# A hybrid streaming encoder step: the five transfers that clear the slot table move from GpSimd's queue, during the dense layer's up projection, to SyncE's queue, behind the qkv weights

## The chip, the cores and the metric

The kernel runs on one core of one Trainium2 chip. The metric is the time of one execution on the device in microseconds (us), as the median of several runs. Engines are named as in the profile: PE is TensorE (matmul), PEld its weight load, DVE VectorE, ACT ScalarE, POOL GpSimd, SP SyncE. SP computes nothing here: it issues DMA transfers from HBM to on-chip memory and waits on semaphores.

## The reference

One step of an encoder with two layers, in 32-bit floats: 256 rows of a new stream and 64 rows of a running one (320 tokens, model width 1024).

```python
for l in range(DEPTH):                       # DEPTH = 2
    if l % 2 == 0:
        mixer = even_mixer(...)              # chunked gMLP gate || HGRN2 recurrence, one output projection
    else:
        mixer = swa(attn_qkv(h, pos, attn_w_in, ...)) @ attn_w_out   # sliding window attention
    x = x + mixer
    x = x + cross_attn(rms_norm(x), memory keys, memory values, ...)
    if l % 2 == 0:
        x = x + (silu(h @ ffn_w1) * (h @ ffn_w3)) @ ffn_w2           # dense, D_FF = 2816
    else:
        logits = h @ router                                          # top 2 of 8 experts
        for e in range(8):
            x = x + gate_full[:, e] * swiglu(h, moe_w1[e], moe_w3[e], moe_w2[e])
```

What matters for this case is the first dense layer (`ffn_w1`, `ffn_w3`, `ffn_w2`), the attention of the second layer that follows it (`attn_w_in` makes q, k and v; `attn_w_out` is its output projection) and the mixture of experts at the end.

## The kernel before, in words

**Stages.** The instructions of each engine are written out by hand, with semaphores between the engines. In order of time in the profile: the even layer's mixer and its cross-attention (to 337 us), the dense layer's up projection (337 to 501), its down projection (501 to 579), the qkv projection and the attention of the odd layer (579 to 709), its output projection and cross-attention (to 805), and the eight experts (from 831 to the end).

**Up projection.** The 2816 columns of `ffn_w1` and `ffn_w3` are worked in 22 tiles of 128 columns, two per turn of a loop of 11 turns. For tile `(i, s)` SP loads two blocks of 512 KB, one of each matrix, into the raw buffer `W13[s]` (`load_w13`, L641), in runs of 128 floats. ACT writes a high part of it (`w13_high`, L1758), DVE the low part, raw minus high (`w13_low`, L2256); PE multiplies with both (`ffn_tile`, L1211, 48 matmuls of 320 columns for one tile). There is one raw buffer for each `s`, so SP may load the next tile into `W13[s]` only when DVE has made the low part of the last one:

```python
with sp.Fori(1, 11) as i:
    for s in range(2):
        sp.wait_ge(sg("w13_low"), 2 * i + s - 1)
        load_w13(i, s)
```

The parts that ACT and DVE write are single for each `s` too: ACT waits until PE has used the last ones (`w13_used`).

**The units behind it.** After the dense layer SP loads seven units of 2 MB each through three ring buffers (`load_unit`, L619): `qkv0`, `qkv1`, `qkv2` (numbers `FIRST` to `FIRST + 2`), `ao0`, `ao1`, `xq1`, `xo1`. Each waits for the last use of the buffer that it writes over; for `ao0` that is the last matmul with `qkv0`. PE multiplies the first block of 128 tokens with `qkv0`, then `qkv1`, then `qkv2` (L1245), then the same for the next block. ACT and DVE split `ao0` and `ao1` into `ao_tile` (L1514, L2020) for the output projection.

**The slot table.** `slots` is an HBM tensor of 25 blocks of 128 rows of 1024 floats. Each token's normed row is scattered into its two experts' blocks (L851, after 825 us), and each expert's block is read back (L855). Rows that get no token must hold zeros, so the table is cleared first: POOL sets the 128 x 128 tile `zeros` (it lies over `prow`) to 0 (L804), and issues five transfers of 2560 KB (L808), each from `zeros`, read over and over in runs of 128 floats. POOL waits after each for its landing. Behind them POOL clears the last rows of `total` (L811) and the table `marks` (L813 to L817), and then goes on with the sums of squares of the third norm (L788). Those start when ACT has made the squares, after the down projection.

Of the kernel before, what the change touches and what calls it, by code (L numbers as in the profile page):

```python
# [36 lines left out]
P = 128  # L37
# [60 lines left out]
def build(nc, a):  # L98
# [10 lines left out]
    def sg(name):  # L109

        if name not in named:
            named[name] = ctx.enter_context(nc.semaphore(name))
        return named[name]
# [20 lines left out]
    def split(ap, k):  # L134
        return ap.rearrange("p (k n) -> p k n", k=k)
# [177 lines left out]
    zeros = prow  # L313
# [3 lines left out]
    slots = nc.dram_tensor("slots", [(PASSES + 1) * P, D], F32, kind="Internal").ap()  # L317
# [207 lines left out]
    def full(eng, key):  # L525

        b, n = use[key]
        eng.wait_ge(bank_full[b], n + 1)
        return bank[b]

    def read(eng, key):

        b, n = use[key]
        eng.wait_ge(bank_free[b], n + 1)
# [9 lines left out]
    FIRST = 14  # L544
# [8 lines left out]
    def unit_slot(n):  # L553
        return (n if n < FIRST else n - FIRST) % 3
# [14 lines left out]
    def unit_source(name):  # L569
        even = {"u": 0, "v": 512, "q": 1024, "f": 1536, "i": 2048, "g": 2560}  # L570
        if name in even:
            return cols(a["even_w_in"][0], even[name])
        kind, n = name[:-1], int(name[-1])
        if kind == "k":
            return cols(a["xattn_w_k"][n], 0)
        if kind == "v":
            return cols(a["xattn_w_v"][n], 0)
        if kind == "xq":
            return cols(a["xattn_w_q"][n], 0)
        if kind == "xo":  # L580
            return a["xattn_w_o"][n].rearrange("(k p) n -> p k n", p=P)
        return cols({"wo": a["even_w_out"], "qkv": a["attn_w_in"], "ao": a["attn_w_out"]}[kind][0], 512 * n)
# [27 lines left out]
    def _(sp):  # L610
# [5 lines left out]
        def load_unit(n):  # L616
            name = UNITS[n]
            k = 4 if name[:2] == "xo" else KC
            sp.dma_start(split(RING[unit_slot(n)], k), unit_source(name)).then_inc(sg(f"ring_full{unit_slot(n)}"), 16)  # L619

        load_unit(0)
        rows = lambda x: x.rearrange("l (k p) -> (l k) p", p=P)
# [39 lines left out]
        for n in range(FIRST, len(UNITS)):  # L662
            if n == FIRST:
                sp.wait_ge(sg("w2_low"), 16)
            elif n < FIRST + 3:
                sp.wait_ge(sg(f"w2_used{FIRST + 2 - n}"), 9)
            else:
                full(sp, LAST_USE[UNITS[n - 3]])
            load_unit(n)


        def load_part(e, n, u):
# [39 lines left out]
    def _(pool):  # L712
# [90 lines left out]
        pool.wait_ge(sg("rope_tables"), 12)  # L803
        pool.memset(zeros, 0.0).then_inc(sg("zeros_set"), 1)  # L804
        pool.wait_ge(sg("zeros_set"), 1)
        for n in range(5):
            rows = slots[n * 5 * P:(n + 1) * 5 * P]
            pool.dma_start(rows.rearrange("(p r) (q n) -> p (r q) n", p=P, n=P),  # L808
                           zeros.unsqueeze(1).broadcast_to([P, rows.shape[0] // 16, P])).then_inc(sg("slots_cleared"), 16)
            pool.wait_ge(sg("slots_cleared"), 16 * n + 16)  # L810
        pool.dma_start(total[T:T + P].rearrange("r (q n) -> r q n", n=P), zeros.unsqueeze(1).broadcast_to([P, D // P, P])) \  # L811
            .then_inc(sg("total_set"), 16)
        pool.memset(mark_none, 0.0).then_inc(sg("zeros_set"), 1)  # L813
# [29 lines left out]
        for b, (t0, n) in enumerate(BLOCKS):  # L843
            for k in range(2):
                pool.indirect_dma_start(marks, bass.IndirectOffsetOnAxis(row_at[0:n, k, b:b + 1].bitcast(I32), 0),
                                        mark[0:n, b, k], None).then_inc(sg("marked"), 16)
        for b, (t0, n) in enumerate(BLOCKS):
            for k in range(2):
                read(pool, ("hnat", b, k))
            for k in range(2):  # L850
                pool.indirect_dma_start(slots, bass.IndirectOffsetOnAxis(row_at[0:n, k, b:b + 1].bitcast(I32), 0),  # L851
                                        hnat[0:n, b], None).then_inc(sg("scattered"), 16)
# [1840 lines left out]
```

## Time and profile before

| | |
|---|---|
| Median of 3 runs | 1600.83 us (1600.18 to 1605.65) |
| Span of the profiled execution | 1604.3 us (its time outside the span is not given) |
| PE busy | 1524.2 us, 95% of the span |
| PEld / DVE / ACT / POOL busy | 1261.7 / 1072.4 / 881.1 / 149.3 us |
| DMA | 393.13 MB, of which 26.28 MB written to HBM |
| Chain that ended last | PE 76%, DVE 4%, DMA 4%, ACT 3% of the span |

The span is that of one execution with the profiler on; the median is of separate runs. Busy time says how long an engine had an instruction in it. The chain that ended last is followed back from the last instruction, at each step to what released it; work on it sets the time. In rows by line, "idle before" is the time that the engine stood still ahead of those instructions, with what ended it. A DMA's "landing" is counted from its issue to the last byte. PEclk is the granted TensorE clock as a share of its upper level of 2.4 GHz (0.5 is 1.2 GHz).

### The profile page before, as it was taken

The page shows a single profiled execution, that of the slowest core. Times are in us where ns is not written, and L with a number is a line of the kernel's source. Part 1 is how long each engine was busy: PE and PEld are TensorE (multiplying, and loading weights), DVE is VectorE, ACT ScalarE, POOL GpSimd, SP SyncE. Part 2 cuts the span into 40 slices and gives each one's busy share as a digit, 9 for nine tenths or more (in the row PEclk, how much of TensorE's full clock was granted, in tenths as well). Part 3 has the DMA queues.
Part 4 walks back from the last instruction along what each step waited for, and adds up shares of the span by engine and source line. Part 5 has one row for each costly group of instructions (what it writes and reads, how often), then busy time and mean ns, then how long its engine had stood idle before and what let it go on. Part 6 is the DMA issues. An engine that isn't in the chain of part 4 may idle for free.

```text
span 1604.3 us, 22107 instructions
## 1 busy us (share of the span) xinstructions
PE 1524.2 (95%) x7941; PEld 1261.7 (79%) x7941; DVE 1072.4 (67%) x1032; ACT 881.1 (55%) x978; POOL 149.3 (9%) x163
## 2 busy tenths in 40 slices
PE   6999999889999999999999999999999999999995
PEld 4997557689999964578888888888888888888884
DVE  4667323555454416656448888888888888888984
ACT  3454113543333233445447777777777777777773
POOL 2012002121000011001140010100001000000100
PEclk9999999999999999999879999999999999999998
DMA  8432323269853441201099999999999999999991
GB/s 263 164 114 86 131 69 132 60 196 300 248 148 118 144 157 53 106 11 53 4 396 396 388 384 389 375 389 380 373 388 359 390 360 389 389 365 388 360 341 47
DMA packets 218432, 393.13 MB, mean 245 GB/s; under 512 B 11507, under 2 KB 84806, under 8 KB 218342
## 3 DMA queue, kind: packets, MB, share of 16 engines
q1 hardware_dynamic: 208646, 359.48, 62.6%
q0 software_dynamic: 9728, 32.91, 6.9%
q8 instruction: 33, 0.54, 0.1%
q14 instruction: 25, 0.20, 0.0%
HBM read 367.38 MB, written 26.28 MB: 245 GB/s over the span
## 4 chain that ended last, share of the span: by engine, by line
PE 76%; DVE 4%; DMA 4%; ACT 3%; issue 2%; SPq 0%; DVEq 0%; POOL 0%; POOLq 0%; ACTq 0%
PE bank L1437 27%; PE bank L1455 14%; PE bank L1211 5%; PE bank L944 5%; PE bank L1232 4%; PE bank L1047 4%; DMA view<-in_ffn_w 4%; PE bank L1245 3%; PE bank L1441 3%; PE bank L929 2%; PE bank L920 2%; PE bank L1465 1%; DVE ffn_w L2256 1%; ACT part L1911 1%; PE bank L1406 1%
## 5 line engine op out<-in xcount | busy, mean ns | idle before, releaser
L2571 DVE TENSOR_TENSOR part<-view,part 128x2048 fp32r<-128x2048 f32 x264 | 604.5, 2291 | 86.4 <-ACT part L1911 86.0
L1911 ACT ACTIVATE part<-view 128x2048 fp32r<-128x2048 f32 x264 | 506.4, 1918 | 133.6 <-PE bank L1437 84.3
L1437 PE MATMUL bank<-part,xg 128*128 128x512 f32 x1920 | 451.7, 392 | 0.7 <-DVE view L2646 0.7
L1437 PEld LDWEIGHTS bank<-part,xg 128*128 128x128 f32 x1920 | 359.3, 189 | 75.0 <-issue 0.8
L1455 PE MATMUL bank<-part,hidT 128*128 128x512 f32 x1056 | 248.0, 390 | 6.8 <-DVE hidT L2608 6.6
L1455 PEld LDWEIGHTS bank<-part,hidT 128*128 128x128 f32 x1056 | 197.6, 188 | 49.2 <-DVE part L2571 8.1
L1211 PE MATMUL bank<-hT,ffn_w 128*128 128x320 f32 x1056 | 156.9, 310 | 9.4 <-DVE ffn_w L2256 6.7
L1211 PEld LDWEIGHTS bank<-hT,ffn_w 128*128 128x128 f32 x1056 | 155.0, 188 | 11.1 <-DVE ffn_w L2256 8.0
L944 PE MATMUL bank<-h,e_tile 128*128 128x320 f32 x576 | 88.7, 314 | 7.0 <-DVE e_tile L2020 3.7
L944 PEld LDWEIGHTS bank<-h,e_tile 128*128 128x128 f32 x576 | 85.7, 190 | 9.8 <-DVE e_tile L2020 4.8
L2256 DVE TENSOR_TENSOR ffn_w<-view,ffn_w 128x2048 fp32r<-128x2048 f32 x22 | 50.4, 2293 | 51.6 <-ACT ffn_w L1758 51.6
L1232 PE MATMUL bank<-gT,ffn_w 128*128 128x320 f32 x528 | 77.6, 309 | 0.0
L1232 PEld LDWEIGHTS bank<-gT,ffn_w 128*128 128x128 f32 x528 | 77.5, 188 | 0.0
L920 PE MATMUL bank<-view,view 128*128 128x128 f32 (+4 forms) x345 | 47.3, 290 | 24.1 <-DMA view<-in_x_sample 10.4
L920 PEld LDWEIGHTS bank<-view,view 128*128 128x128 f32 (+4 forms) x345 | 38.9, 140 | 38.0 <-issue 20.7
L1245 PE MATMUL bank<-view,view 128*128 128x512 f32 (+1 forms) x144 | 66.3, 599 | 1.1 <-DMA view<-in_attn_w_in 1.1
L1758 ACT ACTIVATE ffn_w<-view 128x2048 fp32r<-128x2048 f32 x22 | 42.1, 1914 | 45.1 <-DMA view<-in_ffn_w 27.8
L788 POOL TENSOR_TENSOR view<-view 128x320 f32<-128x320 f32 x35 | 34.2, 977 | 338.7 <-ACT view L1534 338.0
L1047 PE MATMUL bank<-view,view 128*128 128x512 f32 x128 | 59.7, 616 | 1.3 <-DVE view L2173 1.3
L1941 ACT ACTIVATE hidT<-bank 128x512 fp32r<-128x512 f32 (+1 forms) x48 | 27.0, 563 | 59.5 <-PE bank L1465 59.5
L861 POOL DMA_DIRECT2D view<-marks x8 | 4.3, 536 | 566.2 <-DVE view L2602 566.2
L2020 DVE TENSOR_TENSOR e_tile<-view,e_tile 128x1024 fp32r<-128x1024 f32 x24 | 31.1, 1297 | 35.1 <-ACT e_tile L1514 35.1
(304 smaller groups left out, 1616.1 us busy)
## 6 DMA issues: line engine op xcount, KB each, us to landing
view<-in_moe_w SPq DMA_DIRECT2D x528, 512.0 KB, 8.0
view<-in_ffn_w SPq DMA_DIRECT2D x44, 512.0 KB, 6.8
slots<-view POOLq DMA_DIRECT2D x5, 2560.0 KB, 14.5
view<-in_even_w_in SPq DMA_DIRECT2D x6, 2048.0 KB, 10.8
view<-in_ffn_w SPq DMA_DIRECT2D x8, 1408.0 KB, 6.2
view<-in_attn_w_in SPq DMA_DIRECT2D x3, 2048.0 KB, 7.8
view<-in_xattn_w_k SPq DMA_DIRECT2D x2, 2048.0 KB, 10.5
view<-in_xattn_w_v SPq DMA_DIRECT2D x2, 2048.0 KB, 8.6
```

What stands on the lines that cost most here:

```text
L920: ins = nc.tensor.transpose(out[0:n, at:at + rows], x, ident[0:rows, 0:rows])
L944: ins = mm(out[:, 0:T], w[j][:, k], rhs, start=k == 0 and n == 0, stop=k == kc - 1 and n == 2)
L1047: ins = mm(out, hT[:, k, c * P:(c + 1) * P], w[:, k], start=k == 0, stop=k == KC - 1)
L1211: ins = mm(bank[2 * s + w][:, 0:T], w_parts[s][y][:, at:at + P], hT_parts[x][:, k], start=k == 0 and n == 0, stop=k == KC - 1 and n == 2)
L1232: ins = mm(bank[4 + 2 * q + t][:, 0:T], w_parts[t][y][:, k * P:(k + 1) * P], gT[x][:, 11 * s + k], start=s == 0 and k == 0 and n == 0, sto ...
L1245: ins = mm(out[0:n, :], hT[:, k, t0:t0 + n], w[:, k], start=k == 0, stop=k == KC - 1)
L1437: ins = mm(H[g][w], xg[x][:, at], part[u % 3][r][:, (2 * c + w) * 512:(2 * c + w + 1) * 512], start=begin and n == 0, stop=done and n == 2)
L1441: ins = mm(bank[7], xg[x][:, at], part[u % 3][r][:, c * 512:(c + 1) * 512], start=begin and n == 0, stop=done and n == 2)
L1455: ins = mm(Y[half], hidT[x][:, 2 * t + c], split(part[u % 3][r], 2)[:, c, half * 512:(half + 1) * 512], start=g == 0 and t == 0 and c == 0 ...
L1911: A(part[u % 3][0], RAW[u % DEEP], ACT.Copy).then_inc(sg("split_hi"), 1)
L2256: V.tensor_tensor(w_parts[s][1], W13[s], w_parts[s][0].bitcast(F32), ALU.subtract).then_inc(sg("w13_low"), 1)
L2571: V.tensor_tensor(part[u % 3][1], RAW[u % DEEP], part[u % 3][0].bitcast(F32), ALU.subtract).then_inc(sg("split_lo"), 1)
```

## The change

The five transfers leave POOL's program, with POOL's wait behind each. SP issues them, back to back and with no wait between them, right after it has issued the load of `qkv2`; it waits for `zeros_set` first. POOL waits for all five (`slots_cleared` at 80) just ahead of the scatters into `slots`. Sizes, source and destination of each transfer stay as they were.

```diff
@@ -667,6 +667,12 @@
             else:
                 full(sp, LAST_USE[UNITS[n - 3]])
             load_unit(n)
+            if n == FIRST + 2:
+                sp.wait_ge(sg("zeros_set"), 1)
+                for q in range(5):
+                    rows = slots[q * 5 * P:(q + 1) * 5 * P]
+                    sp.dma_start(rows.rearrange("(p r) (q n) -> p (r q) n", p=P, n=P),
+                                 zeros.unsqueeze(1).broadcast_to([P, rows.shape[0] // 16, P])).then_inc(sg("slots_cleared"), 16)
@@ -803,11 +809,6 @@
         pool.wait_ge(sg("rope_tables"), 12)
         pool.memset(zeros, 0.0).then_inc(sg("zeros_set"), 1)
         pool.wait_ge(sg("zeros_set"), 1)
-        for n in range(5):
-            rows = slots[n * 5 * P:(n + 1) * 5 * P]
-            pool.dma_start(rows.rearrange("(p r) (q n) -> p (r q) n", p=P, n=P),
-                           zeros.unsqueeze(1).broadcast_to([P, rows.shape[0] // 16, P])).then_inc(sg("slots_cleared"), 16)
-            pool.wait_ge(sg("slots_cleared"), 16 * n + 16)
         pool.dma_start(total[T:T + P].rearrange("r (q n) -> r q n", n=P), zeros.unsqueeze(1).broadcast_to([P, D // P, P])) \
             .then_inc(sg("total_set"), 16)
         pool.memset(mark_none, 0.0).then_inc(sg("zeros_set"), 1)
@@ -844,6 +845,7 @@
             for k in range(2):
                 pool.indirect_dma_start(marks, bass.IndirectOffsetOnAxis(row_at[0:n, k, b:b + 1].bitcast(I32), 0),
                                         mark[0:n, b, k], None).then_inc(sg("marked"), 16)
+        pool.wait_ge(sg("slots_cleared"), 80)
         for b, (t0, n) in enumerate(BLOCKS):
             for k in range(2):
                 read(pool, ("hnat", b, k))
```

SP's queue from the qkv weights to the first expert weights, in the changed kernel (`view_68`, `view_69` and `view_70` are the three ring buffers, `view_50` is `zeros`, L674 the new issue):

```order
L619 DMA view_68<-in_attn_w_in 128x8x512 [waits w2_low]
L619 DMA view_69<-in_attn_w_in 128x8x512 [waits w2_used1]
L619 DMA view_70<-in_attn_w_in 128x8x512 [waits w2_used0]
L674 DMA slots<-view_50 5120x1x128 [waits zeros_set]
L674 DMA slots<-view_50 5120x1x128 x4
L619 DMA view_68<-in_attn_w_out 128x8x512 [waits bank_full0]
L619 DMA view_69<-in_attn_w_out 128x8x512 [waits bank_full1]
```

The five stand between the third load of `attn_w_in` and the first of `attn_w_out`; before, those two loads followed each other.

POOL's program from the sums of squares ahead of the clearing to those behind it (`view_96` is their running sum, `view_64` holds what `marks` is set to), before the change:

```order
L788 TENSOR_TENSOR view_96<-view_96 128x320 [waits sq_sum,sq_ready] x6
L804 MEMSET view_50 128x128 [waits rope_tables]
L808 DMA slots<-view_50 5120x1x128 [waits zeros_set]
L808 DMA slots<-view_50 5120x1x128 [waits slots_cleared] x4
L811 DMA total<-view_50 1024x1x128 [waits slots_cleared]
L813 MEMSET view_64 128x100
L815 CAST view_64<-view_49 128x25 [waits zeros_set]
L817 DMA marks<-view_64 128x100 [waits zeros_set]
L788 TENSOR_TENSOR view_96<-view_96 128x320 [waits sq_ready,marks_cleared]
```

And the same stretch in the changed kernel:

```order
L794 TENSOR_TENSOR view_96<-view_96 128x320 [waits sq_sum,sq_ready] x6
L810 MEMSET view_50 128x128 [waits rope_tables]
L812 DMA total<-view_50 1024x1x128 [waits zeros_set]
L814 MEMSET view_64 128x100
L816 CAST view_64<-view_49 128x25 [waits zeros_set]
L818 DMA marks<-view_64 128x100 [waits zeros_set]
L794 TENSOR_TENSOR view_96<-view_96 128x320 [waits sq_ready,marks_cleared]
```

The five issues are gone, and the transfer to `total` follows the memset of `zeros` at once.

## Rows read from the trace of the kernel before

**Rows 1.** The page: chain by engine and by line; groups of the up projection's engines.

```profile
PE 76%; DVE 4%; DMA 4%; ACT 3%; issue 2%; SPq 0%; DVEq 0%; POOL 0%; POOLq 0%; ACTq 0%
...
L1211 PEld LDWEIGHTS bank<-hT,ffn_w 128*128 128x128 f32 x1056 | 155.0, 188 | 11.1 <-DVE ffn_w L2256 8.0
...
L1758 ACT ACTIVATE ffn_w<-view 128x2048 fp32r<-128x2048 f32 x22 | 42.1, 1914 | 45.1 <-DMA view<-in_ffn_w 27.8
```

**Rows 2.** PE in order of time, 316 to 440: start, us, instructions, idle before.

```profile
341.54 18.01 PE L1211 MATMUL bank<-hT,ffn_w 128*128 128x320 f32 x120
362.09 14.35 PE L1211 MATMUL bank<-hT,ffn_w 128*128 128x320 f32 x96 [2.54 <-DVE ffn_w L2256]
...
408.60 14.36 PE L1211 MATMUL bank<-hT,ffn_w 128*128 128x320 f32 x96 [1.21 <-DVE ffn_w L2256]
```

**Rows 3.** Chain that ended last: two turns of the up projection, and the stretch behind them.

```profile
343.29 14.48 DMA view<-in_ffn_w
...
378.06 10.66 DMA view<-in_ffn_w
...
388.74 1.92 ACT ffn_w L1758
...
390.68 2.30 DVE ffn_w L2256
...
423.67 77.71 PE bank L1211 x528
```

**Rows 4.** The line of the up projection's loads, 337 to 424: issue ns min/median/max, landing.

```profile
L641 SPq DMA_DIRECT2D view<-in_ffn_w x22: 372/1526/3468, 336.3 to 423.8; - x22
...
DMA to landing us min/median/max: 4.0/9.0/14.5
```

**Rows 5.** The same line, 424 to 500.

```profile
L641 SPq DMA_DIRECT2D view<-in_ffn_w x18: 373/455/541, 423.8 to 478.2; - x18
...
DMA to landing us min/median/max: 3.8/4.6/5.3
```

**Rows 6.** The tile slots: the clears on POOL; and their row among the DMA issues.

```profile
L808 POOL DMA_DIRECT2D slots<-view x5: 1911/1911/1955, 340.0 to 400.5; - x5
...
slots<-view POOLq DMA_DIRECT2D x5, 2560.0 KB, 14.5
```

**Rows 7.** Stretches: from:to, length, busy by engine (instructions), PEclk, DMA share, GB/s.

```profile
337.00:424.00 87.00, 79.66 (x532) 78.19 (x533) 39.29 (x45) 32.25 (x36) 13.45 (x12) 1.00 1.05 305
...
581.00:593.00 12.00, 12.00 (x34) 5.75 (x33) 0.00 (x0) 1.55 (x6) 0.86 (x1) 1.00 0.90 336
593.00:634.00 41.00, 41.00 (x125) 18.88 (x125) 17.93 (x20) 9.32 (x28) 6.82 (x4) 1.00 0.00 1
```

**Rows 8.** The qkv weights: SP's issues, their landing, and PE's matmuls with them.

```profile
L619 SPq DMA_DIRECT2D view<-in_attn_w_in x3: 379/379/1567, 572.3 to 579.3; - x3
...
DMA to landing us min/median/max: 7.6/7.8/12.8
...
578.85 1.99 SPq L619 DMA_DIRECT2D view<-in_attn_w_in  x2
...
587.56 14.00 PE L1245 MATMUL bank<-view,view 128*128 128x512 f32 x32
```

**Rows 9.** The output projection's weights: SP's issues, ACT's first split of them.

```profile
634.18 12.13 SPq L619 DMA_DIRECT2D view<-in_attn_w_out  x2
...
699.18 1.05 ACT L1514 ACTIVATE ao_tile<-view 128x1024 fp32r<-128x1024 f32 x1
```

**Rows 10.** POOL in order of time: behind the clears, and the first scatter into slots.

```profile
573.82 6.04 POOL L788 TENSOR_TENSOR view<-view 128x320 f32<-128x320 f32 x6 [155.12 <-ACT view L1534]
...
825.42 0.96 POOL L851 DMA_INDIRECT slots<-view,view  x1 [0.30 <-issue]
```

**Rows 11.** Stretches with a lowered clock (columns as in rows 7).

```profile
763.00:766.00 3.00, 3.00 (x12) 1.90 (x11) 1.61 (x3) 1.54 (x2) 0.00 (x0) 0.52 0.00 0
766.00:769.00 3.00, 3.00 (x20) 2.33 (x19) 1.99 (x5) 0.00 (x0) 0.00 (x0) 0.91 0.00 0
```

## The prediction

> **What bounds the kernel now.** I read the chain that ended last first. PE holds 76% of the span, DMA 4% [rows 1], so a change to transfers counts only where the chain leaves PE for a load. The page's groups say where that is: the up projection's weight loads of PE (L1211) stood 8.0 us behind DVE's split, and ACT's split ahead of DVE stood 27.8 us behind the landing of `in_ffn_w` [rows 1]. PE in order of time then shows that this lies in one stretch. From the 120 matmuls at 341.54 us on there are four groups of 96, two tiles each, and a gap on `ffn_w` ahead of each group [rows 2]; a fifth ends at 423.67, and from there 528 matmuls, eleven tiles, run through in 77.71 us [rows 3]. The clears on POOL's queue start at 340.0, the last is issued at 400.5, and their landing takes 14.5 us each [rows 6]. So the gaps and the clears cover the same stretch.
>
> The chain shows one turn of that loop: a load of 10.66 us, ACT 1.92, DVE 2.30, which sum to 14.88 [rows 3]. The turns themselves are (408.60 - 362.09) / 3 = 15.50 us long [rows 2], so 0.62 goes to issue and semaphores. PE has less work than that: a matmul takes 77.71 / 528 = 0.1472 us [rows 3], two tiles 96 x 0.1472 = 14.13. The loop runs at the pace of a load, by 1.4 us a turn, and by more in the first turn, whose load took 14.48 [rows 3].
>
> **What the removal gives.** From 341.54 to 423.67 are 82.13 us. In them PE does 120 + 4 x 96 = 504 matmuls [rows 2], which at 0.1472 are 74.18. The difference, **7.95 us**, is the stall; PE's weight loads count the same by another way, 8.0 [rows 1].
>
> Does it all go? What is late next is read from the same line once the clears are over. Beside them the loads landed in 4.0 to 14.5 us, median 9.0, and SP's issues took up to 3468 ns [rows 4]; behind them 3.8 to 5.3, median 4.6, with issues of 541 ns at most [rows 5]. With 5.3 a turn is 5.3 + 1.92 + 2.30 + 0.62 = 10.1 us, and 14.13 covers it with 4.0 to spare: PE sets the pace. What stays on POOL's queue moves up to 340: the transfer to `total`, a fifth of one clear in size (1024 runs against 5120), and the small one to `marks`. One clear beside it made the first load 14.48 - 5.3 = 9.2 longer; a fifth of that is 1.8, less than the 4.0. I take 7.95 for this part. Below it the bound is 0, if something else holds the loop; above, nothing more is to be had, since PE then never stands still there.
>
> **What the five issues cost on SP.** They are put behind the load of `qkv2`, and the DMA engines move 336 GB/s from 581 to 593 for `qkv1` and `qkv2`, then nothing until 634 [rows 7]. Two things can be hit.
>
> First, `qkv2` itself. The three loads landed after 7.6, 7.8 and 12.8 us [rows 8]. `qkv1`, issued at 578.85, must be the 7.8, because PE starts with it at 587.56, ahead of 578.85 + 12.8 [rows 8]. `qkv2`, issued at 579.3, then lands at 592.1. PE wants it after the 16 matmuls with `qkv1`, at 587.56 + 7.00 = 594.56, so 2.5 us are spare. A transfer behind a load on the same queue is in the trace: `qkv1`, with `qkv2` 0.4 us behind it, took 7.8, `qkv0`, with nothing behind it for 6 us, 7.6. That gives a cost of 0.2, inside the spare 2.5. The other end is what the clears did from another queue: 4.6 became 9.0 [rows 4, 5]. At that factor `qkv2` takes 25.0, lands at 604.3 and is 9.8 late. I take **0**, since the row with the same queue is the nearer one, and keep 9.8 for the range.
>
> The Trainium skill speaks to both ends. "DMA: Bandwidth & Descriptors", section "Issuing engines are not separate DMA queues", says that transfers from any engine run on the same 16 DMA engines and interleave; by that alone the crowding would only move from the `ffn` loads to `qkv2`, and the sum would be +1.9. Its section "Queues, rings and completion order" says that a DMA engine takes turns between queues but consumes one queue in order; by that the clears start behind `qkv2` and the sum stays -7.95. The doubling with two queues and the 0.2 with one agree with the second; no run here yet shows a store behind a load.
>
> Second, what SP issues next: `ao0` at 634.18 [rows 9], in the same queue behind 5 x 2.62 = 13.1 MB. At the 305 GB/s of clears and loads together [rows 7] they need 43 us, at one per 14.5 us [rows 6] 72.5. Counted from 593 they end at 636 to 666. If SP is held in its issues, it is free by then too. `ao0` lands 7.6 us later (`qkv0`'s landing, same size), at 674 at the latest, and ACT first wants it at 699.18 [rows 9]. The cost is **0**, with 25 us of cover. The loads behind it are wanted later still.
>
> **What POOL gains and pays.** Five issues of 1.9 us [rows 6] and their waits leave it; its next work waits for ACT until 573.82 anyway [rows 10], so this gives 0. The new wait stands ahead of the scatter at 825.42 [rows 10], some 160 us after the latest landing: 0.
>
> **The sum.** -7.95 + 0 + 0. On the profiled execution that is a span of 1604.3 - 7.95 = 1596.3; its time outside the span is not given, and the span lies 3.5 above the median of 1600.83. I carry the difference over: 1600.83 - 7.95 = **1592.9 us**. What can be told from no change is about 0.5%, 8.0 us, so the border of "faster" is 1592.8, and the forecast sits on it.
>
> **Rivals.**
> - *`qkv2` is late.* The engines go through the clears unevenly, and stores crowd the tail of the load. Against it stands the 0.2 above; for it, that no row shows a store there. Halfway to the upper end it is 4.9 late: 1597.8; at the end 1602.7. Chance 0.12.
> - *Slower: the clears hold up `ao0`.* They now stand in the queue that feeds the attention. It decides when they run past 699.18 - 7.6 = 691.6, that is 98.6 us, or under 133 GB/s. At 29 us each, twice the measured landing, they end at 738, `ao0` lands at 745.6, 46.4 late: 1592.9 + 46.4 = 1639. Against it: even beside the loads and with a wait after each they made 2.62 MB in 14.5 us, 181 GB/s. Chance 0.07.
> - *The change does nothing for PE.* If the loop had another reason for its pace, 1600.8. Against it stand the 77.71 us without a gap as soon as the clears are over. Chance 0.04.
> - *The clock falls elsewhere.* Behind the dense layer the granted clock drops to 1.2 GHz in places, as at 763 to 769, where it is 0.52 and then 0.91 of the upper level [rows 11]: some 3.4 us at the lower one. What comes earlier by 8 us may meet one such stretch less or more; each is worth up to half of it, 1.7 us, two of them 3.4. Fewer: 1589.5 to 1591.2, chance 0.10. More: 1594.6 to 1596.3, chance 0.09. The Trainium skill, "TensorE: Matmul & The Clock Gate", section "Part 1: The HAM clock gate", says that the monitor runs freely and is not reset by the kernel, so such places differ from run to run. No run here shows that yet; by it this case hangs on chance, not on the change.
>
> **How the numbers follow.** The forecast itself has 0.58; half of it lies on either side of 1592.8, 0.30 below and 0.28 above. Faster: 0.30 + 0.10 = 0.40. Same: 0.28 + 0.09 + 0.12 + 0.04 = 0.53. Slower: 0.07. The range goes from 1589.0, just under two cold stretches fewer, to 1600.0, which takes in most of the late `qkv2`. It leaves out the slow case (0.07), no effect (0.04), the worst of `qkv2` (0.03) and a little at the lower end (0.03).
>
> **What would show it.** Right: no gap on `ffn_w` in PE's order of time and eleven turns at 14.1 us; loads of `in_ffn_w` at 4 to 6 us throughout; PE with `qkv2` straight behind `qkv1`; the five clears landed by 670; ACT's first `ao_tile` about 8 us earlier and not behind a DMA. Wrong: PE waiting for `in_attn_w_in` a second time, ACT waiting for `in_attn_w_out`, or PE still stopping on `ffn_w` with short loads.

## The result, and the profile after

The changed kernel took 1594.19 us in the median of 13 runs (1588.18 to 1601.01), the kernel before 1603.93 in 13 (1598.46 to 1613.69). The ratio is 0.9932, with an interval of 0.9913 to 0.9952: faster by 0.68%. The forecast was 1592.9. Two later comparisons gave 0.9944 [0.9921, 0.9966] and 0.9954 [0.9932, 0.9977].

The page of the changed kernel, chain by engine and by line, then the groups of the up projection (busy us, mean ns, idle before):

```profile
PE 80%; DVE 4%; ACT 3%; issue 2%; DMA 1%; DVEq 0%; POOL 0%; POOLq 0%; ACTq 0%
...
L1213 PE MATMUL bank<-hT,ffn_w 128*128 128x320 f32 x1056 | 158.3, 313 | 2.6 <-DVE view L2052 2.6
...
L1760 ACT ACTIVATE ffn_w<-view 128x2048 fp32r<-128x2048 f32 x22 | 42.1, 1913 | 36.7 <-PE bank L1213 36.7
```

DMA fell from 4% of the chain [rows 1] to 1%. ACT's split stood 27.8 us behind loads; now it stands only behind PE, and nothing of PE's idle time is put down to `ffn_w`. The 2.6 us left belong to the norm ahead of the stage, as before.

PE in order of time, 316 to 440, which answers to [rows 2], and the chain that ended last:

```profile
336.44 6.56 PE L1213 MATMUL bank<-hT,ffn_w 128*128 128x320 f32 x24 [2.64 <-DVE view L2052]
...
343.14 97.05 PE L1213 MATMUL bank<-hT,ffn_w 128*128 128x320 f32 x659
```

```profile
343.54 151.35 PE bank L1213 x1032
...
494.89 67.77 PE bank L1234 x462
...
702.59 21.28 PE bank L946 x144
...
807.61 8.51 PE bank L1408 x48
...
818.06 19.33 PE bank L1439 x72
```

The five gaps are gone: 1032 matmuls run without a break, at 14.1 us for two tiles, as forecast. The first 24 took 6.56 us, where they took 3.78 before, because the clock was low just there: PEclk was 0.50 from 336 to 340, and 1.00 in the kernel before from 337 to 341. The profiles below show that this differs from run to run, in both kernels.

The up projection's loads (answering to [rows 4, 5]), the qkv loads [rows 8], the clears on SP, and the loads of `attn_w_out`, each with issue times in ns and the landing in us:

```profile
L641 SPq DMA_DIRECT2D view<-in_ffn_w x44: 368/532/1846, 290.5 to 471.7; - x44
...
DMA to landing us min/median/max: 3.9/5.2/8.4
```

```profile
L619 SPq DMA_DIRECT2D view<-in_attn_w_in x3: 378/379/1641, 565.8 to 572.8; - x3
...
DMA to landing us min/median/max: 7.7/8.0/13.0
```

```profile
L674 SPq DMA_DIRECT2D slots<-view x5: 2235/9046/14280, 574.5 to 608.1; - x5
...
DMA to landing us min/median/max: 18.8/21.3/25.1
```

```profile
L619 SPq DMA_DIRECT2D view<-in_attn_w_out x2: 374/376/378, 627.8 to 639.6; - x2
...
DMA to landing us min/median/max: 7.6/7.8/8.0
```

`qkv2`, with 13.1 MB of stores behind it, landed after 13.0 us; it was 12.8. It arrived at 572.8 + 13.0 = 585.8, and PE wanted it 7.0 us after the start of the second row here:

```profile
573.57 7.13 PE L1247 MATMUL bank<-view,view 128*128 128x512 f32 x16 [1.24 <-DMA view<-in_attn_w_in]
...
581.18 14.00 PE L1247 MATMUL bank<-view,view 128*128 128x512 f32 x32
```

at 588.2: 2.4 us spare. The stretches behind it (from:to, length, busy by engine, PEclk, DMA share, GB/s) show PE without an idle moment beside a full DMA. The DMA engines then fall idle near 635:

```profile
587.00:628.00 41.00, 41.00 (x125) 18.87 (x124) 18.30 (x20) 9.32 (x28) 7.21 (x4) 1.00 1.00 300
...
632.00:636.00 4.00, 4.00 (x20) 1.50 (x20) 2.90 (x12) 1.69 (x10) 0.00 (x0) 1.00 0.74 283
636.00:640.00 4.00, 4.00 (x24) 1.94 (x22) 2.94 (x11) 1.76 (x7) 0.00 (x0) 1.00 0.00 0
```

That end is the landing of `ao0`, the first of the two loads of `attn_w_out` (627.8 + 8.0 at most). The clears were done earlier, by 608.1 + 25.1 = 633.2 at the latest. The trace's packets give both ends of them: the last packet of `qkv2` ends at 585.4, the first of the clears starts at 584.9, and their last ends at 629.1. So the clears did stand behind `qkv2`.

ACT's first split of `ao_tile` waits for no DMA:

```profile
692.86 1.05 ACT L1516 ACTIVATE ao_tile<-view 128x1024 fp32r<-128x1024 f32 x1
```

**Where the 11.9 us between the two profiled spans lie** (1604.3 and 1592.4), by the same piece of PE's chain in both:

| Piece begins | before | after | difference | its change |
|---|---|---|---|---|
| up projection, first matmul | 337.63 | 336.44 | -1.2 | -1.2 |
| down projection | 501.38 | 494.89 | -6.5 | -5.3 |
| output projection | 708.92 | 702.59 | -6.3 | +0.2 |
| gathering for the first expert (L1406, now L1408) | 815.54 | 807.61 | -7.9 | -1.6 |
| first expert | 831.05 | 818.06 | -13.0 | -5.1 |
| last transfer to `total` | 1589.91 | 1577.88 | -12.0 | +1.0 |

The up projection gave 5.3, which is the stall of 7.95 less the 2.78 of the slow first 24 matmuls. The attention, with the clears in it, took the same time: 129.0 us from the first qkv matmul to the output projection in both profiles, and 129.1 and 128.9 in the two later profiles of the changed kernel. The 5.1 us ahead of the first expert are no transfer: the same 48 matmuls took 13.32 us before, in this row of its chain, and 8.51 after. PEclk was 0.50 from 820 to 829 in the kernel before and 1.00 from 808 to 817 in the changed one.

```profile
815.54 13.32 PE bank L1406 x48
```

So one pair of profiles agrees with the forecast in the stage that was changed, and carries some 4 us of something else. The runs have to say whether that belongs to the change.

### The profile page after: what moved, and what is told of

Its sections match the earlier page's. It is cut to its first block, busy times and chain, and to the rows that moved or that the text cites. A ratio compares the mean times of both kernels' runs of the same rounds, so it can differ in the third digit from the quotient of the medians.

```text
span 1592.4 us, 22107 instructions
## 1 busy us (share of the span) xinstructions
PE 1517.8 (95%) x7941; PEld 1258.9 (79%) x7941; DVE 1073.4 (67%) x1032; ACT 881.5 (55%) x978; POOL 142.3 (9%) x158
## 4 chain that ended last, share of the span: by engine, by line
PE 80%; DVE 4%; ACT 3%; issue 2%; DMA 1%; DVEq 0%; POOL 0%; POOLq 0%; ACTq 0%
PE bank L1439 28%; PE bank L1457 14%; PE bank L1213 10%; PE bank L946 5%; PE bank L1234 4%; PE bank L1049 4%; PE bank L1247 3%; PE bank L1443 3%; PE bank L931 2%; PE bank L922 1%; PE bank L1467 1%; ACT part L1913 1%; PE bank L1155 1%; PE bank L1297 1%; PE bank L1408 1%
## 6 DMA issues: line engine op xcount, KB each, us to landing
slots<-view SPq DMA_DIRECT2D x5, 2560.0 KB, 21.3
```

## The experiments

**1 and 2. Both kernels again, unedited, with the clock of each run.**

> The kernel before, unchanged, to have the granted clock of each of its runs. Two theories for why the measured gain (1603.93 against 1594.19, 9.7 us) is above the 7.95 us of the stall. Chance: the low clock falls in other places from run to run, in both kernels alike; then at equal mean clock (say 0.980) this kernel's span lies 7 to 9 us above that of the changed one, the two sets of mean clocks overlap, and the mean of the differences over many runs goes towards 8. Clock: PE's gaps in the up projection also cost it the upper clock there in some runs; then this kernel's mean clock is lower than the changed one's by 0.002 or more in the median, and the difference stays at 10 or above. In its profile both expect PE's weight loads in the up projection to stand about 8 us on ffn_w.

> The changed kernel, unchanged, on the same chip, as the partner of the kernel before. Chance: median 1592 to 1596, spans against mean clock on one line with a slope of some 1.3 us for 0.001 of clock (the 13 runs so far go from 1599.3 at 0.975 to 1586.5 at 0.985), and that line 7 to 9 us under the one of the kernel before. Clock: its clocks lie above those of the kernel before by 0.002 or more.

Measured: 1603.71 (12 runs) and 1593.62 (6). In the kernel before PE's gaps were smaller this time. First the start of the stage in its first profile, then this one in order of time:

```profile
337.63 3.78 PE L1211 MATMUL bank<-hT,ffn_w 128*128 128x320 f32 x24 [2.64 <-DVE view L2050]
```

```profile
336.29 5.31 PE L1211 MATMUL bank<-hT,ffn_w 128*128 128x320 f32 x24 [2.64 <-DVE view L2050]
...
360.68 14.35 PE L1211 MATMUL bank<-hT,ffn_w 128*128 128x320 f32 x96 [0.94 <-DVE ffn_w L2256]
375.73 14.34 PE L1211 MATMUL bank<-hT,ffn_w 128*128 128x320 f32 x96 [0.70 <-DVE ffn_w L2256]
391.42 14.35 PE L1211 MATMUL bank<-hT,ffn_w 128*128 128x320 f32 x96 [1.34 <-DVE ffn_w L2256]
```

PE's weight loads stood 6.3 us on `ffn_w`, against 8.0 in the first profile [rows 1]: the stall differs from run to run. The clock at the start of the stage explains most of it. In the first profile the first 24 matmuls took 3.78 us and the first gap was 2.54 [rows 2]; here they took 5.31 and the gap was 0.94. From the first matmul to the end of that gap it is 24.46 and 24.39 us: the load sets this end, and what PE loses to a low clock ahead of it comes off the gap.

On the two theories this job does not decide. The mean clock was 0.9801 over these 12 runs against 0.9822 over 6, and the medians lie 10.1 us apart: by the two signs set above that is the theory "clock". At equal clock, though, the difference is 7 to 9 us, as "chance" expects (the table in experiment 9). The sides of 12 and 6 runs are small, so both kernels were run once more there.

**3. Fewer clears in the attention.** The last three of the five are left out, so 15 blocks of the table are never cleared.

```diff
-                for q in range(5):
+                for q in range(2):
...
-        pool.wait_ge(sg("slots_cleared"), 80)
+        pool.wait_ge(sg("slots_cleared"), 32)
```

> The changed kernel with only the first two of the five clears (10 blocks; the blocks behind them are then not cleared). If the clears are wholly hidden in the attention, the time is that of the changed kernel within 2 us, although 7.9 of 13.1 MB are gone and the DMA engines are idle 27 us earlier (at about 610). If they hold something up there (PE, ACT or DVE at work beside 290 GB/s), the stretch from the first qkv matmul to the output projection is shorter by up to the same three fifths of that cost; it was 129.0 us in both profiles so far (579.95 to 708.92 and 573.57 to 702.59), so I expect 129.0 again.

Measured: 1596.10 (12 runs), not faster than the changed kernel beside it (1593.62) but 2.5 us slower, just outside the 2 us expected, at a mean clock of 0.9798. From the first qkv matmul to the output projection its profile shows 132.5 us, not the 129.0 expected: 3.5 longer, with less traffic there.

```profile
569.61 7.13 PE bank L1247 x16
...
702.12 21.28 PE bank L946 x144
```

One stretch of this profile, of the changed kernel's and of the second profile of the kernel before, which has no clear there (columns as above, PEclk is the third number from the end):

```profile
655.00:675.00 20.00, 20.00 (x67) 11.93 (x66) 13.73 (x30) 6.12 (x24) 3.02 (x2) 0.57 0.20 76
655.00:675.00 20.00, 16.07 (x86) 10.08 (x84) 19.00 (x40) 8.79 (x35) 3.45 (x3) 1.00 0.31 106
655.00:675.00 20.00, 17.98 (x65) 10.45 (x64) 13.22 (x33) 7.84 (x33) 3.02 (x2) 0.67 0.32 105
```

The clock was low here, and so it was in the kernel before, whose attention took 133.9 us in that profile without any clear. So the 3.5 us go with the clock and not with traffic, and taking away 7.9 MB of stores gained nothing: they are hidden. The 2.5 us the other way were asked again (experiment 9).

**4. Two clears in the up projection, none later.** Again 15 blocks stay uncleared.

```diff
-        for n in range(5):
+        for n in range(2):
             rows = slots[n * 5 * P:(n + 1) * 5 * P]
```

> The kernel before with only the first two of the five clears on GpSimd in the up projection, none later (the other blocks are not cleared). If the stall is one per turn that a clear stands beside, PE loses what it lost in the first two turns of the kernel before, 2.9 + 1.3 us = 4.1 us, and the time lies about 4 above the changed kernel, 1598. If the first clear alone or the start of the loop made the stall, it stays near 8; if GpSimd's transfers were not its cause, 0 or 8.

Measured: 1599.55 (12 runs). PE in order of time:

```profile
360.59 14.34 PE L1211 MATMUL bank<-hT,ffn_w 128*128 128x320 f32 x96 [1.34 <-DVE ffn_w L2256]
376.26 63.91 PE L1211 MATMUL bank<-hT,ffn_w 128*128 128x320 f32 x434 [1.33 <-DVE ffn_w L2256]
```

Two clears, two gaps, and none behind the one that ends at 376.26. PE's weight loads stood 3.2 us, half or less of the 6.3 to 8.0 with five, and less than the 4.1 expected: the clock was low at the start here too (5.05 us for the first 24 matmuls), and the first gap smaller. The stall is one per turn beside a clear; with two it was 1.6 a turn, with five 1.3 to 1.6.

Experiments 5 to 8 are one run each. Their traces are read for waits; a difference of a few us between their times says nothing.

**5. The same queue, the old hour.** The clears are issued by SP behind the first loads of the up projection, and no longer behind `qkv2`.

```diff
         load_w2(0, 0)
+        sp.wait_ge(sg("zeros_set"), 1)
+        for q in range(5):
+            rows = slots[q * 5 * P:(q + 1) * 5 * P]
+            sp.dma_start(rows.rearrange("(p r) (q n) -> p (r q) n", p=P, n=P),
+                         zeros.unsqueeze(1).broadcast_to([P, rows.shape[0] // 16, P])).then_inc(sg("slots_cleared"), 16)
         with sp.Fori(1, 11) as i:
...
```

> The five clears stay on SyncE's queue, back to back, but are issued during the up projection, behind the first loads of it. One queue in order: the weights of the third tile stand behind 13.1 MB, which at the 290 GB/s of the changed kernel take 45 us; PE ends its first two tiles at about 351 and waits for ffn_w until about 390, so one gap of 35 to 42 us and a time of 1630 to 1636. Only the hour counts and not the queue (the engines take turns whatever the queue, as between two queues): gaps of 1 to 3 us a turn, 8 in all, 1602 as before.

Measured: 1641.77 (one run; the kernel before beside it 1602.17). SP's queue, the end of the wait in the chain, then PE:

```profile
337.38 37.88 SPq L655 DMA_DIRECT2D slots<-view  x5
375.65 34.68 SPq L641 DMA_DIRECT2D view<-in_ffn_w  x10
```

```profile
375.65 8.70 SPq L641
384.44 7.09 DMA view<-in_ffn_w
```

```profile
396.01 44.22 PE L1212 MATMUL bank<-hT,ffn_w 128*128 128x320 f32 x289 [43.06 <-DVE ffn_w L2257]
```

One gap of 43.06 us, a little over the 35 to 42 expected; the time lies 6 us above the 1630 to 1636 expected. The load that PE needed came late for two reasons: SP itself was held in the five issues until 375.3, and the load behind them took 8.70 us more to issue and 7.09 to land. The run does not separate the order in the queue from the held issuer. SP is not a better issuer as such: at the old hour it makes things far worse. The gain needs the new hour, and by experiment 7 also the same queue there.

**6. One clear ahead of `qkv2`, four behind it.**

```diff
+            if n == FIRST + 2:
+                sp.wait_ge(sg("zeros_set"), 1)
+                rows = slots[0:5 * P]
+                sp.dma_start(rows.rearrange("(p r) (q n) -> p (r q) n", p=P, n=P),
+                             zeros.unsqueeze(1).broadcast_to([P, rows.shape[0] // 16, P])).then_inc(sg("slots_cleared"), 16)
             load_unit(n)
...
-                for q in range(5):
+                for q in range(1, 5):
```

> The changed kernel with one of the five clears ahead of the load of qkv2 and four behind it. One queue in order: 2.62 MB at 290 GB/s put 9 us on the landing of qkv2 (13.0 in the changed kernel), 2.4 of which are spare: PE waits 5 to 7.5 us for it, ahead of the third group of qkv matmuls, and the stretch from the first qkv matmul to the output projection grows from 129.0 to 134 to 137. No order within the queue: qkv2 lands as in the changed kernel or up to 3 later, and PE waits less than 1.

Measured: 1602.91 (one run). SP's issues in order of time, then PE:

```profile
573.41 11.22 SPq L619 DMA_DIRECT2D view<-in_attn_w_in  x1
584.67 31.06 SPq L679 DMA_DIRECT2D slots<-view  x4
```

```profile
593.54 8.93 PE L1252 MATMUL bank<-view,view 128*128 128x512 f32 x16 [6.39 <-DMA view<-in_attn_w_in]
```

PE waited 6.39 us, within the 5 to 7.5 expected. The same clear behind `qkv2` costs nothing, ahead of it 6.4 and, with the clock low after the gap (PEclk 0.53 from 590 to 597), 8.93 instead of 7 us for the next 16 matmuls. With that the stretch to the output projection grew from 129.0 to 137.35, just above the 134 to 137 expected.

**7. One clear from GpSimd at the new hour, four from SP.** It counts on `total_set`: one wait on it is added ahead of the scatter (32), the later one goes from 64 to 80, and `slots_cleared` is awaited at 64.

```diff
...
         sum_squares(3)
+        rows = slots[0:5 * P]
+        pool.dma_start(rows.rearrange("(p r) (q n) -> p (r q) n", p=P, n=P),
+                     zeros.unsqueeze(1).broadcast_to([P, rows.shape[0] // 16, P])).then_inc(sg("total_set"), 16)
...
```

> The changed kernel with one of the five clears issued by GpSimd behind its third sums of squares, at about 576, while qkv1 and qkv2 are on their way from SyncE's queue; four stay on SyncE behind qkv2. Two queues take turns: qkv2 lands 6 to 9 us later than 13.0 and PE waits 3 to 7 us for it (the rival of the prediction, in the small). If the queue made no difference, PE waits for nothing there, as in the changed kernel.

Measured: 1601.8 (one run). Chain, then PE:

```profile
569.50 20.05 DMA view<-in_attn_w_in
```

```profile
589.60 9.47 PE L1251 MATMUL bank<-view,view 128*128 128x512 f32 x16 [4.40 <-DMA view<-in_attn_w_in]
```

`qkv2` landed 7 us later than in the changed kernel, and PE waited 4.40. This is the prediction's rival "`qkv2` is late", made to happen: from another queue a clear holds up a load that is already on its way (the clear was issued at 572.3, `qkv2` at 569.5), from the same queue it does not. The queue is not all that differs: by the trace's packets GpSimd's clear moves in 4096 bytes at a time, SP's in 512. That order decides on SP's queue is seen in the changed kernel itself, where the clears' packets start as those of `qkv2` end.

**8. Three times the clears.** Ten more transfers into a spare tensor; the scatter waits for all 15.

```diff
+                for q in range(10):
+                    rows = spare[q * 5 * P:(q + 1) * 5 * P]
+                    sp.dma_start(rows.rearrange("(p r) (q n) -> p (r q) n", p=P, n=P),
+                                 zeros.unsqueeze(1).broadcast_to([P, rows.shape[0] // 16, P])).then_inc(sg("slots_cleared"), 16)
...
```

> The changed kernel with ten more transfers of the same size behind the five, into a spare HBM tensor: 39.3 MB. It tests the point from which the slower rival decides. At 290 GB/s they end 135 us after the qkv weights, at about 722; the first load of attn_w_out stands behind them and lands at about 725 to 730, where ACT wanted it at 693: 30 to 40 us late, 1625 to 1635, with ACT or SP seen to wait for it. If the load did not stand behind them, it lands within 25 us of about 628 and the time stays at 1592 to 1597.

Measured: 1629.0 (one run). SP's queue, and ACT:

```profile
615.27 92.99 SPq L679 DMA_DIRECT2D spare<-view  x10
708.31 10.67 SPq L620 DMA_DIRECT2D view<-in_attn_w_out  x2
```

```profile
726.52 1.06 ACT L1521 ACTIVATE ao_tile<-view 128x1024 fp32r<-128x1024 f32 x1 [32.07 <-DMA view<-in_attn_w_out]
```

32 us late, inside the 30 to 40 expected, with SP held in the issues until 708. The slower rival is a real mechanism; 13.1 MB stay short of its point, 39.3 MB pass it.

**9. The clock once more.** The changed kernel and the one of experiment 3, on one chip.

> The changed kernel once more, beside the kernel before and the one with two clears on the same chip. Over 19 runs its mean clock was 0.9817 against 0.9797 for 41 of the kernel before, and 0.9798 for 12 of the kernel with two clears, which has no stall either. Chance: the three come out within 0.001 of each other, and this one's median lies at 1594 to 1597. Clock: it stays 0.0015 or more above the kernel before, and the kernel with two clears rises with it.

> The changed kernel with only the first two of the five clears, once more. Hidden clears: mean within 1.5 us of the changed kernel in the same job, after the 2.1 us by which it was slower in the last one. If the five clears help the clock in the attention, it is again 2 us slower at a mean clock lower by 0.0015 or more.

Measured: 1593.05 and 1594.98 (12 runs each), the kernel before 1601.32 (23). In this job alone the mean clocks were 0.9809, 0.9799 and 0.9806: within 0.001 of each other, as "chance" expects. The mean times of the first two, 1595.1 and 1596.0, lie within the 1.5 us expected of hidden clears. The changed kernel's median lies 1 us under the 1594 to 1597 expected.

In all runs whose clock is known, but for those of experiments 5 to 8, with one straight line of time against mean clock fitted to the four kernels together, of a common slope (1.25 us for each 0.001 of clock):

| Kernel | runs | mean time | mean clock | time at clock 0.980 | below before |
|---|---|---|---|---|---|
| before | 64 | 1603.8 | 0.9800 | 1603.8 | |
| changed | 31 | 1594.6 | 0.9814 | 1596.3 | 7.5 (standard error 0.6) |
| two clears, in the attention | 24 | 1596.2 | 0.9799 | 1596.0 | 7.8 (0.6) |
| two clears, in the up projection | 12 | 1598.6 | 0.9800 | 1598.6 | 5.2 (0.8) |

At one clock the change is worth 7.5 us, and the kernel with two hidden clears the same. The changed kernel's runs had a clock higher by 0.0014, worth 1.7 us. That the missing stall gives this is contradicted by the third row: that kernel has no stall in the up projection either, and yet the clock of the kernel before. That the clears in the attention help the clock is not excluded by these runs (0.0015 between the second and the third row, with a standard error of 0.0006). The traces show where the two kernels differ: with two clears PEclk was 0.57 from 655 to 675 in both profiles and the attention took 132.5 us both times, with five it was 0.83 to 1.00 and 128.9 to 129.1 in three. But the number of clears does not order the other profiles: with none there PEclk was 0.83 and 0.67 in the two of the kernel before, and with all five in experiment 7 it was 0.52 from 662 to 687. The cause stays open.

The profiles also show what the stall is worth in its own stage, from the first matmul of the up projection to the down projection:

| Profile | first 24 matmuls, us | up projection, us |
|---|---|---|
| before, first | 3.78 | 163.75 |
| before, second | 5.31 | 163.48 |
| changed, first | 6.56 | 158.45 |
| changed, second | 5.31 | 157.21 |
| changed, third | 5.05 | 156.95 |
| two clears, in the attention, first | 3.80 | 155.70 |
| two clears, in the attention, second | 3.78 | 155.68 |

With the clears beside it the stage took nearly the same time in both profiles, since the wait for the loads hides the slow start of the second. Without them a slow start adds to the stage. So the missing stall is worth 8.1 us in this stage where PE starts at the upper clock (163.75 less 155.69), and 5.0 to 6.8 in the three profiles of the changed kernel, which spent part or all of the start at the lower one.

## Why the prediction was right

- **The stall, -7.95.** By the mean of all runs the kernel became 9.2 us faster, at equal clock 7.5. The mechanism is shown by kernels that differ in it: five clears beside the loop give five gaps, two give two, none give none. The size differs by run, 8.0 and 6.3 in two profiles, so 7.95 was at the upper end of what one profile may show: it is the value with the upper clock at the start of the stage, which the prediction's profile happened to have.
- **What is late next.** PE, as forecast: loads of 3.9 to 8.4 us, and one run of 1032 matmuls. The 8.4, above the 4 to 6 named as the sign, is one of the four loads issued between 334 and 343, near the transfer to `total` at 338.8; PE waited for none of them.
- **`qkv2`, 0 between 0 and 9.8.** It landed after 13.0 where 12.8 plus some 0.2 was forecast. Experiment 7 shows the other end: 7 us more from another queue. The rule of the Trainium skill ("DMA: Bandwidth & Descriptors", section "Queues, rings and completion order") that a DMA engine takes turns between queues but works through one in order agrees with this: 20.05 us for a clear on another queue, 13.0 for clears behind it on the same one, 20.1 for a clear ahead of it (experiment 6).
- **`ao0`, 0 with 25 us of cover.** The clears ran at some 297 GB/s (13.1 MB from 584.9 to 629.1), near the 305 taken; the bracket, moved by the 6 us that this profile runs ahead, was 630 to 660, and they ended at its early side. The load landed after 7.6 to 8.0 us, at 636, 57 us before ACT wanted it.
- **POOL, 0.** Its next work waits for ACT as before, until 567.3, and its first scatter, at 817.5, comes long after the clears.
- **The border.** The forecast of 1592.9 was 0.50% under a median of only three runs; the odds were 0.53 for "same" and 0.40 for "faster", and the measured 0.68% fell on the faster side by its point, with an interval that reaches across 0.5% (0.48 to 0.87%). The median of three runs lay 3 us under that of 13. That the forecast came within 1.3 us of the measured 1594.19 is in part luck: a base 3.1 us too low met a gain 1.8 us larger (9.74 between the medians, not 7.95). Since one kernel's own runs spread over 13 to 17 us, a forecast this near the border could not be decided from one profile.

## What to carry to other kernels

A transfer that nothing waits for still has a price when it runs beside a single-buffered load loop: look for the stretch in which loads, split and PE have no spare time, and move bulk stores to one where DMA is idle and PE is not. Put them behind the last urgent load on the same queue, not on another one, and count how long what follows in that queue can wait. Judge a gain of half a per cent at equal clock, or with many runs. A wait can hide a low clock ahead of it: once the wait is gone, the low clock shows.

## What was not expected

- **SP is held in the issue, not only the data in the queue.** An issue of a clear took up to 14.3 us in the changed kernel and 21.3 in experiment 7; the issue of `qkv2` behind one clear took 11.2 (experiment 6). Whatever stands behind such a transfer in SP's program starts late by that much. In the changed kernel SP was free again at 574.47 + 42.69 = 617, 12 us ahead of the last packet of the clears, and 11 ahead of its next load.
- **The spread of the runs is the clock's.** One kernel's runs went from 1588 to 1605 us, and follow the mean granted clock by 1.25 us for 0.001; in experiment 9's fit 2.5 us of scatter are left. The same 48 matmuls ahead of the first expert took 13.32 us in one profile of the kernel before and 8.51 in another, and 8.51, 13.13 and 8.51 in three of the changed kernel. So the rival "the clock falls elsewhere" came true to both sides: one such place was worth up to 4.8 us between two profiles, more than the 1.7 to 3.4 given to it.
